# Sixteen experts written out one after the other, against two written out and seven turns of a register loop

## The chip, the cores and the metric

The kernel runs on one core of a Trainium2 chip. The metric is the device time of one execution in microseconds. Three runs of the kernel before gave 4692.52, 4688.94 and 4680.14 us; their median is 4688.94 us.

## The reference

Two layers of a transformer-like trunk work on 128 prompt tokens and 1024 sample tokens. In each layer a group of mixers (attention, two kinds of linear attention) is followed by an expert-choice mixture of experts. All of it is in 32-bit floats. The change touches the mixture of experts alone:

```python
def expert_choice_ffn(xm, l, W):
    aff = jax.nn.softmax((xf @ W['w_router'][l]).astype(jnp.float32), axis=-1)
    cap = EC_CAPACITY * t // N_EXPERTS
    gate, idx = lax.top_k(aff.T, cap)
    xe = xf[idx]
    h = jax.nn.silu(jnp.einsum('ecd,edf->ecf', xe, W['w_e1'][l])) * jnp.einsum('ecd,edf->ecf', xe, W['w_e3'][l])
    ye = jnp.einsum('ecf,efd->ecd', h, W['w_e2'][l]) * gate[..., None].astype(xm.dtype)
    out = jnp.zeros_like(xf).at[idx.reshape(-1)].add(ye.reshape(-1, d))
```

There are 16 experts a layer. Each takes the 128 sample tokens and the 16 prompt tokens that like it best (144 columns), and has three weight matrices of 1024 x 1024.

## The kernel before, in words

The program is a row of stages for each layer: `front` (modulation and input projection), `scan` (the mixers), `mixer_output` (output projection, router), `experts`; after the second layer a last residual. Between two stages all engines meet at a barrier. Inside a stage each engine has a stream of instructions of its own, written out by hand, and the streams are held together by semaphores.

In `experts` (line 2345) every engine has a function `body(e, s, first)` for expert `e` and buffer half `s`, and the helper `turns(eng, body)` at line 2389 calls it for all 16 experts. It is a Python loop, so that each engine's stream holds every expert written out, with all numbers of `e` (semaphore counts, addresses) as constants. One turn of it, by engine:

- SP (SyncE) loads the weights. An expert is cut in 8 slices `j` of 128 hidden columns, each with three transfers of 512 KB (lines 2406 to 2408), into a ring of 4 buffers. It waits at line 2405 until the slice of four before has been used (`w_used`). After slice 1 it also loads the row of affinities for the expert after next (line 2412).
- PE (TensorE) makes for each slice the up products (line 2491: 16 matmuls in the program, each two passes on the chip) and one slice later the down products (line 2499: 8 matmuls). Between them stand the turning of the expert's output of before (lines 2466, 2470), of the next expert's input (lines 2456, 2458), and the selection matmuls for the expert after next (lines 2477, 2478).
- ACT (ScalarE) applies the activation to half of each slice's product (line 2539), and copies part of the down products out at the end (line 2543).
- DVE (VectorE) multiplies the two halves (line 2638), ranks the tokens for the expert after next, scales the next input and the last output (lines 2599 to 2611), and copies its part of the down products out (line 2660).
- POOL (GpSimd) gathers the next expert's tokens and adds the last expert's output to memory with indirect transfers (lines 2423, 2431).

The order on each engine is that of the source; no planner changes it. The last things in PE's turn are the selection matmuls and `down_products(KF - 1)`; the first of the next turn is `up_products(0)`, behind a wait for its input (`xT_done`, line 2503) and one for its weights (`w_in`, line 2486).

Of the kernel before, what the change touches and what calls it, by code (L numbers as in the profile page):

```python
# [49 lines left out]
E_N = 16  # L50
# [2294 lines left out]
def experts(nc, T, B, l):  # L2345
# [11 lines left out]
    with stage(nc, "ffn", l) as st:  # L2357
# [30 lines left out]

        def turns(eng, body):

            for e in range(E_N):
                body(e, e % 2, e == 0)

        with st.block() as block:
            @block.sync
            def _(sp):
                for e, to in enumerate((row0, row)):
                    sp.dma_start(to[:], T["affT"][e:e + 1, :].to_broadcast([P, ROWS])).then_inc(row_in, 16)

                def body(e, s, first):  # L2400
                    for j in range(KF):
                        r = j % RING
                        c = slice(j * P, (j + 1) * P)

                        sp.wait_ge(w_used[r], e * PER + j // RING + 1)
                        sp.dma_start(w1[:, r], T["w_e1"][l, bass.ds(e, 1), :, c].rearrange("a (k p) n -> p (a k) n", p=P)).then_inc(w_in[r], 16)
                        sp.dma_start(w3[:, r], T["w_e3"][l, bass.ds(e, 1), :, c].rearrange("a (k p) n -> p (a k) n", p=P)).then_inc(w_in[r], 16)
                        sp.dma_start(w2[:, r].rearrange("p k n -> p (k n)"), T["w_e2"][l, bass.ds(e, 1), c, :].rearrange("a p n -> p (a n)")).then_inc(w_in[r], 16)
                        if j == 1:

                            sp.wait_ge(ranked, e + 3)
                            sp.dma_start(row[:], T["affT"][bass.ds(e + 2, 1), :].to_broadcast([P, ROWS])).then_inc(row_in, 16)
                turns(sp, body)
                sp.wait_ge(row_in, 16 * (E_N + 2) + 1)

            @block.gpsimd
            def _(pool):
# [21 lines left out]
                def body(e, s, first):  # L2439
# [4 lines left out]
                    if not first:  # L2444
                        scatter(e - 1)
                turns(pool, body)
                scatter(E_N - 1)
                pool.wait_ge(gathered, l * ((E_N + 1) * 32) + (E_N + 1) * 32)

            @block.tensor  # L2450
            def _(pe):
# [31 lines left out]
                def body(e, s, first):  # L2483
# [38 lines left out]
                    pick(e + 2)  # L2522
                    down_products(KF - 1)
                turns(pe, body)
                turn_y(E_N - 1, 0)
                turn_y(E_N - 1, 1)
# [299 lines left out]
```

## Time and profile before

| what | value |
|---|---|
| median of three runs | 4688.94 us |
| the profiled execution: its own time | 4692.52 us |
| the profiled execution: span of its instructions | 4690.7 us |
| TensorE busy | 4015.4 us (86%) |
| VectorE busy | 2181.9 us (47%) |
| the two expert stages, from the first product to the last | about 1467 to 2290 us and 3777 to 4619 us |
| transfers | 836.27 MB, mean 178 GB/s |

The profile is one execution, 3.58 us above the median. Spans are from the first instruction. PE stands for matmuls, PEld for the weight loads that go with them; the two overlap. A letter q behind an engine's name marks what its sequencer does (waits, issues of transfers) without the engine.

### The profile page before, as it was taken

To read this page: it belongs to the slowest core of one execution; us is meant where nothing else is said; L and a number is where in the kernel's file an instruction comes from. 1 tells how busy PE (TensorE), PEld (TensorE's weight loads), DVE (VectorE), ACT (ScalarE), POOL (GpSimd) and SP (SyncE) were. 2 spreads that over 40 slices of the span, in tenths; PEclk is the share of its full clock that TensorE was granted. 3 is DMA by queue.
4 is the path that set the end of the run, shared out by engine and by line. 5 is a ranking of instruction groups with operands and counts; after the bars stand their busy time and mean duration, and the time that the engine had idled before them with its cause. 6 is when DMAs were issued, how large, how long until landed. Compare 5 with 4: busy or idle time off the path is not lost. (4 is left out here: it accounts for less than half of the span.)

```text
span 4690.7 us, 81486 instructions
## 1 busy us (share of the span) xinstructions
PE 4015.4 (86%) x34010; PEld 3138.1 (67%) x34010; DVE 2181.9 (47%) x4932; ACT 970.1 (21%) x1898; POOL 1050.0 (22%) x1092
## 2 busy tenths in 40 slices
PE   4999867887695999999779996787876789999994
PEld 3444446666455999999744444566663489999994
DVE  3334054555465445444453432645545554445444
ACT  1233134333110000000033322433331100000001
POOL 0035034444120010001030540444422100010003
PEclk8999987778896999999989998877888889999997
DMA  7456343331426999999663744233215289999995
GB/s 256 169 208 214 121 109 73 74 65 30 163 77 198 281 270 276 273 279 271 190 230 136 263 159 105 61 73 74 47 35 183 98 236 272 280 270 276 277 274 183
DMA packets 822555, 836.27 MB, mean 178 GB/s; under 512 B 91976, under 2 KB 667528, under 8 KB 816044
## 3 DMA queue, kind: packets, MB, share of 16 engines
q1 hardware_dynamic: 740716, 711.23, 50.8%
q10 hardware_dynamic: 69856, 80.89, 5.1%
q0 software_dynamic: 11616, 38.94, 3.7%
q8 instruction: 269, 4.41, 0.4%
q14 instruction: 98, 0.80, 0.1%
HBM read 698.83 MB, written 132.10 MB: 177 GB/s over the span
## 5 line engine op out<-in xcount | busy, mean ns | idle before, releaser
L2491 PE MATMUL ffn_hb<-ffn_xT,ffn_w 128*128 128x144 f32 x8192 | 1058.0, 288 | 13.4 <-DMA ffn_w<-in_w_e 6.8
L2491 PEld LDWEIGHTS ffn_hb<-ffn_xT,ffn_w 128*128 128x128 f32 x8192 | 1028.5, 191 | 16.2 <-DMA ffn_w<-in_w_e 7.4
L509 PE MATMUL front_acc<-front_w,front_xmT 128*128 128x512 f32 (+2 forms) x2304 | 880.2, 542 | 17.5 <-DVE front_xmT L768 17.5
L509 PEld LDWEIGHTS front_acc<-front_w,front_xmT 128*128 128x128 f32 x2304 | 438.9, 193 | 445.5 <-issue 419.0
L2499 PE MATMUL ffn_acc<-ffn_hT,ffn_w 128*128 128x144 f32 x4096 | 547.9, 287 | 0.0
L2499 PEld LDWEIGHTS ffn_acc<-ffn_hT,ffn_w 128*128 128x128 f32 x4096 | 519.2, 190 | 0.8
L2539 ACT ACTIVATE ffn_en<-ffn_hb 128x144 f32<-128x144 f32 x256 | 74.3, 290 | 1483.6 <-PE ffn_hb L2491 1477.6
L2423 POOL DMA_INDIRECT ffn_xe<-scratch_xhat,ffn_g_idx x34 | 34.5, 1014 | 1376.8 <-DVEq L2593 1376.8
L2638 DVE TENSOR_TENSOR ffn_hT<-ffn_en,ffn_hb 128x144 f32<-128x144 f32 x256 | 77.7, 304 | 529.2 <-ACT ffn_en L2539 528.4
L2215 PE MATMUL mixer_acc<-mixer_wout,mixer_oT 128*128 128x512 f32 x576 | 253.2, 598 | 0.0
L2562 DVE TENSOR_SCALAR_CACHE_REDUCE ffn_junk<-ffn_row,ffn_pair 128x128 f32<-128x128 f32 (+2 forms) x324 | 245.5, 758 | 6.3 <-DVE ffn_yp L2611 4.9
L1775 POOL TENSOR_TENSOR scan_prod<-scan_Tb,scan_NB 128x30 f32<-128x30 f32 (+5 forms) x300 | 182.8, 609 | 193.7 <-POOLq L1792 171.0
L1334 PE MATMUL scan_ring<-x_res 128*128 128x512 f32 (+1 forms) x400 | 186.2, 600 | 42.3 <-ACT x_res L1635 30.2
L1931 DVE TENSOR_REDUCE scan_top<-x_res 128x1 f32<-128x1152 f32 (+1 forms) x72 | 88.8, 1233 | 245.7 <-ACT x_res L1639 222.8
L579 POOL TENSOR_TENSOR x_res<-x_res,front_wc 128x1536 f32<-128x1536 f32 x18 | 75.3, 4186 | 556.3 <-DMA x_res<-scratch_proj 556.3
L2215 PEld LDWEIGHTS mixer_acc<-mixer_wout,mixer_oT 128*128 128x128 f32 x576 | 109.5, 193 | 130.9 <-issue 130.9
L2561 DVE TENSOR_SCALAR_CACHE_REDUCE ffn_junk<-ffn_row,ffn_pair 128x128 f32<-128x128 f32 (+6 forms) x252 | 187.3, 743 | 4.4
L1334 PEld LDWEIGHTS scan_ring<-x_res 128*128 128x128 f32 x400 | 80.5, 227 | 142.9 <-ACT x_res L1635 76.3
L1777 POOL TENSOR_TENSOR scan_Tb<-scan_Tb,scan_prod 128x30 f32<-128x30 f32 (+5 forms) x300 | 163.9, 546 | 23.5
L1315 PE MATMUL scan_ring<-x_res 128*128 128x64 f32 x1168 | 153.4, 290 | 0.9 <-ACT x_res L1662 0.9
L1315 PEld LDWEIGHTS scan_ring<-x_res 128*128 128x128 f32 x1168 | 151.1, 209 | 1.4 <-ACT x_res L1662 1.2
L1756 POOL TENSOR_TENSOR scan_PM<-scan_la,ids_sb 128x2048 f32<-128x2048 f32 (+1 forms) x10 | 33.2, 3323 | 508.0 <-PE scan_pA L1206 261.8
(322 smaller groups left out, 5333.9 us busy)
## 6 DMA issues: line engine op xcount, KB each, us to landing
ffn_w<-in_w_e SPq DMA_DIRECT2D x768, 512.0 KB, 6.4
x_res<-in_w_mod SPq DMA_DIRECT2D x40, 1024.0 KB, 5.7
x_res<-scratch_proj SPq DMA_DIRECT2D x36, 768.0 KB, 6.1
scratch_proj<-front_out ACTq DMA_DIRECT2D x90, 256.0 KB, 2.2
ffn_row<-scratch_affT SPq DMA_DIRECT2D x36, 576.0 KB, 6.3
front_w<-in_w_in ACTq DMA_DIRECT2D x8, 2048.0 KB, 11.2
scan_qk<-scratch_qkv SPq DMA_DIRECT2D x16, 1024.0 KB, 10.1
scratch_qkv<-x_res SPq DMA_DIRECT2D x18, 768.0 KB, 3.4
```

Source lines behind the costliest of these rows:

```text
L509: mm = pe.matmul(acc[:, U % 2, 0:size], xmT[:, k, t * P:(t + 1) * P], w[:, n % 2, k, 0:size], start=k == 0, stop=k == KD - 1)
L1315: mm = pe.matmul(b[:, P:P + VD], probT[:, k * P:(k + 1) * P], kv[:, h % 2, KEYS_W + (j0 + k) * VD:KEYS_W + (j0 + k + 1) * VD], start=k == ...
L1334: mm = pe.matmul(ring[:, i % 2, 0:size], qT[:, n % 4, :], kv[:, h % 2, k0 + at:k0 + at + size], start=True, stop=True)
L1775: pool.tensor_tensor(x, wide(Tb[:, 0:i, i], n), NB[:, i + 1:32, i].unsqueeze(1).to_broadcast([P, i, n]), ALU.mult).then_inc(own, step())
L1777: pool.tensor_tensor(Tb[:, 0:i, i + 1:32], Tb[:, 0:i, i + 1:32], x, ALU.add).then_inc(own, step())
L1931: dve.tensor_reduce(top[:, c], prob[:, n % 2, 0:w], AX.X, ALU.max).then_inc(own, step())
L2215: mm = pe.matmul(acc[:, t % 2, n * 512:(n + 1) * 512], oT[:, t % 2, k, :], wout[:, k, n * 512:(n + 1) * 512], start=k == 0, stop=k == KD - 1)
L2491: mm = pe.matmul(hb[:, b, i * CAP:(i + 1) * CAP], w[:, r, k, :], xT[:, s, k, :], start=k == 0, stop=k == KD - 1)
L2499: mm = pe.matmul(part(c), w2[:, r, c, :], hT[:, b, :], start=j == 0 and c % PER_BANK == 0, stop=j == KF - 1, skip_group_check=True)
L2561: dve.tensor_scalar(junk[:, 0:a - lo], row[:, lo:a], mine, 0.0, ALU.is_ge, ALU.add, accum_out=counts[:, t, 0:1]).then_inc(own, step())
L2562: dve.tensor_scalar(junk[:, a - lo:hi - lo], row[:, a:hi], mine, 0.0, ALU.is_gt, ALU.add, accum_out=counts[:, t, 1:2]).then_inc(own, step())
L2638: dve.tensor_tensor(hT[:, b, :], en[:, b], hb[:, b, CAP:2 * CAP], ALU.mult).then_inc(h_done, 1)
```

## The change

`turns` no longer writes 16 experts out. The experts 0 and 1 are still written out, with constants; the other 14 become a loop that each engine runs by itself, with a counter `i` in a register: seven turns (`i` from 1 to 7) of two experts each (`i * 2` and `i * 2 + 1`). The loop closes with an addition and a compare-and-branch on each engine, taken six times in a layer. Every number that depends on `e` is worked out from the register by instructions of the sequencer.

```diff
         def turns(eng, body):
 
-            for e in range(E_N):
-                body(e, e % 2, e == 0)
+            body(0, 0, True)
+            body(1, 1, False)
+            with eng.Fori(1, E_N // 2) as i:
+                for s in range(2):
+                    body(i * 2 + s, s, False)
```

Line numbers behind `turns` grow by 3. In the loop of one layer PE has 466 matmuls of the program, 32 register instructions, 12 waits that stand alone and 60 waits that compare with a register; SP has 50 transfers and 39 register instructions; ACT has 21, DVE 49 and POOL 7 register instructions. A row named ISA below is such a register instruction that holds several sums in one.

First PE, at the border between two experts, before: `ffn_hb` is the bank of the up products, `ffn_acc` that of the down products, `ffn_trp` takes the selection and small transposes, `ffn_tr` the large ones.

```order
L2499 MATMUL ffn_acc<-ffn_hT,ffn_w_0 128x144 x8
L2477 MATMUL ffn_trp<-ffn_pair,ffn_sel 128x2 x8
L2478 MATMUL ffn_trp<-ffn_pair,ffn_sel 16x2
L2499 MATMUL ffn_acc<-ffn_hT,ffn_w_0 128x144 x8
L2491 MATMUL ffn_hb<-ffn_xT,ffn_w_0 128x144 x16
L2466 MATMUL ffn_tr<-masks_sb,ffn_yT 128x128 x8
```

The same border after, where the loop closes. After the branch PE goes on with the piece below it.

```order
L2502 MATMUL ffn_acc<-ffn_hT,ffn_w_0 128x144 x8
L2478 REGISTER_ALU
L2480 MATMUL ffn_trp<-ffn_pair,ffn_sel 128x2 x8
L2481 MATMUL ffn_trp<-ffn_pair,ffn_sel 16x2
L2499 REGISTER_ALU
L2502 MATMUL ffn_acc<-ffn_hT,ffn_w_0 128x144 x8
L2393 REGISTER_ALU
L2393 COMPARE_AND_BRANCH
```

The head of the loop on PE, to which the branch goes back:

```order
L2393 ISA
L2489 ISA
L2494 MATMUL ffn_hb<-ffn_xT,ffn_w_0 128x144 x16
L2467 ISA
L2469 MATMUL ffn_tr<-masks_sb,ffn_yT 128x128 x8
```

The matmuls are the same and in the same order; new are the register instructions between them and the branch.

SP, the loads of slices 0 and 1 of an expert, before:

```order
L2406 DMA ffn_w_0<-in_w_e 128x8x128
L2407 DMA ffn_w_0<-in_w_e 128x8x128
L2408 DMA ffn_w_0<-in_w_e 128x1024
L2406 DMA ffn_w_0<-in_w_e 128x8x128
L2407 DMA ffn_w_0<-in_w_e 128x8x128
L2408 DMA ffn_w_0<-in_w_e 128x1024
L2412 DMA ffn_row<-scratch_affT 128x1152
```

And at the head of SP's loop after:

```order
L2393 ISA
L2409 ISA
L2409 DMA ffn_w_0<-in_w_e 128x8x128
L2410 DMA ffn_w_0<-in_w_e 128x8x128
L2411 DMA ffn_w_0<-in_w_e 128x1024
L2409 ISA
L2409 DMA ffn_w_0<-in_w_e 128x8x128
L2410 DMA ffn_w_0<-in_w_e 128x8x128
L2411 ISA
L2411 DMA ffn_w_0<-in_w_e 128x1024
L2414 REGISTER_ALU
L2415 ISA
```

The transfers stand in the same order, with one or two register instructions ahead of each slice.

## Rows read from the trace of the kernel before

**Rows 1.** The page: busy time by engine, and the last chain by engine.
```profile
PE 4015.4 (86%) x34010; PEld 3138.1 (67%) x34010; DVE 2181.9 (47%) x4932; ACT 970.1 (21%) x1898; POOL 1050.0 (22%) x1092
...
q8 instruction: 269, 4.41, 0.4%
...
POOL 1%; DMA 0%; issue 0%; POOLq 0%; SPq 0%; ACT 0%
```

**Rows 2.** Stretches of 50 us in the expert stage: busy us and counts, clock.
```profile
core 0: us, PE busy (x) PEld busy (x) DVE busy (x) ACT busy (x) POOL busy (x), PEclk, DMA share, GB/s
1517.00:1567.00 50.00, 50.00 (x417) 49.60 (x415) 23.14 (x76) 3.15 (x10) 4.76 (x4) 1.00 0.95 273
...
2217.00:2267.00 50.00, 50.00 (x416) 49.60 (x415) 25.38 (x83) 2.86 (x9) 4.83 (x4) 1.00 0.95 272
```

**Rows 3.** Who waited on PEld from 1492 to 2290 us: total, times, longest.
```profile
PEld ffn_trp L2458 <- issue: 2.5, 15, 0.2
```

**Rows 4.** Transfers from 1492 to 2290 us: queues (packets, MB, share), then issues.
```profile
q8 instruction: 52, 0.85, 0.5%
...
ffn_row<-scratch_affT SPq DMA_DIRECT2D x15, 576.0 KB, 6.3
...
ffn_xp<-scratch_xhat,ffn_g_idx POOLq DMA_INDIRECT x15, 4.2
```

**Rows 5.** Timeline of PEld at the border between experts 1 and 2.
```profile
1576.79 2.03 PEld L2499 LDWEIGHTS ffn_acc<-ffn_hT,ffn_w 128*128 128x128 f32 x16
1578.75 1.88 PEld L2477 LDWEIGHTS ffn_trp<-ffn_pair,ffn_sel 128*128 128x128 f32 x16
...
1580.77 2.01 PEld L2499 LDWEIGHTS ffn_acc<-ffn_hT,ffn_w 128*128 128x128 f32 x16
1582.72 3.99 PEld L2491 LDWEIGHTS ffn_hb<-ffn_xT,ffn_w 128*128 128x128 f32 x32
```

**Rows 6.** The wait that stands alone ahead of up_products(0), in 1580 to 1592 us.
```profile
L2486 PEldq EVENT_SEMAPHORE  x1: 51/51/51, 1580.8 to 1580.8; - x1
```

**Rows 7.** All transfers of the execution: the small load of the scan.
```profile
scan_beta<-scratch_gates SPq DMA_DIRECT2D x16, 8.0 KB, 2.2
```

**Rows 8.** Timeline of PE where it sat idle, in the scan and in the mixer stage.
```profile
1076.25 1.10 PE L1361 MATMUL scan_pA<-scan_E,masks_sb 128*128 128x512 f32 x2 [2.18 <-DVE scan_A L1820]
...
3571.04 1.97 PE L2192 MATMUL mixer_ring<-masks_sb,mixer_o 128*128 128x128 f32 x8 [3.90 <-DVE mixer_o L2268]
```

**Rows 9.** Clock around these two (columns as in rows 2).
```profile
3570.90:3574.20 3.30, 3.16 (x10) 2.43 (x11) 2.36 (x3) 1.75 (x3) 0.00 (x0) 0.50 0.00 0
3574.30:3585.00 10.70, 10.70 (x26) 4.75 (x25) 7.81 (x10) 1.50 (x4) 5.58 (x6) 1.00 0.15 49
1070.00:1085.00 15.00, 12.12 (x251) 9.71 (x243) 14.84 (x17) 3.97 (x10) 2.05 (x2) 1.00 0.11 27
```

**Rows 10.** Timelines of ACT and DVE at the same border as rows 5.
```profile
1583.04 0.83 ACT L2543 ACTIVATE ffn_yT<-ffn_acc 128x432 f32<-128x432 f32 x2 [5.64 <-PE ffn_acc L2499]
1586.96 0.29 ACT L2539 ACTIVATE ffn_en<-ffn_hb 128x144 f32<-128x144 f32 x1 [3.09 <-PE ffn_hb L2491]
...
1583.04 0.61 DVE L2660 COPY ffn_yT<-ffn_acc 128x432 f32<-128x432 f32 x1 [1.82 <-PE ffn_acc L2499]
1587.28 0.30 DVE L2638 TENSOR_TENSOR ffn_hT<-ffn_en,ffn_hb 128x144 f32<-128x144 f32 x1 [3.63 <-ACT ffn_en L2539]
```

**Rows 11.** SP's queue around the border, and line 2408 over the whole execution.
```profile
1579.06 0.38 SPq L2406 DMA_DIRECT2D ffn_w<-in_w_e  x1
1579.48 0.58 SPq L2407 DMA_DIRECT2D ffn_w<-in_w_e  x1
1580.11 2.52 SPq L2408 DMA_DIRECT2D ffn_w<-in_w_e  x1
1583.03 0.37 SPq L2406 DMA_DIRECT2D ffn_w<-in_w_e  x1
...
DMA to landing us min/median/max: 5.6/7.9/9.6
```

## The prediction, made before the changed kernel had run

> **What bounds the kernel now.** I read the page first. PE is busy for 86% of the span and no other engine for half of it, and the chain that ended last covers only some per cent (the last residual), so it says nothing on the stage that changes [rows 1]. Next come stretches of 50 us in the expert stage: PE is busy for 50.00 of 50.00 us at a granted clock of 1.00, from the second expert to the last [rows 2]. The waits say the same from the other side: from 1492 to 2290 us the only idle time on PEld is 15 times 0.2 us (2.5 us in all) [rows 3]. So PE sets the pace of this stage, and the stage is full. Two things follow. Nothing that the change takes away elsewhere can be given back in time. And each microsecond in which PE's sequencer has nothing to issue, beyond what it issued ahead, is added in full, since PE has no idle time to catch up with. Transfers come close behind: the DMA engines are busy for 0.95 at 273 GB/s, but at PE's pace, not above it.
>
> **The change part by part.** What engines compute and move stays as it is. New are (a) a taken branch backwards on each engine, (b) the register instructions, (c) waits that compare with a register, and less is (d) the length of the program.
>
> (a) The loop has seven turns, so its branch is taken six times a layer, 12 times in all, on each engine. The question is where the code at the head of the loop comes from. The profile shows code being loaded: queue q8 made 269 packets of 4.41 MB [rows 1], which is 16.4 KB each, and 4.41 MB over 68,020 matmuls and weight loads is 65 bytes for one instruction, so q8 carries PE's code, about 256 instructions a packet. In the stretch 1492 to 2290 us it made 52 packets [rows 4], one in 15.3 us, and PE and PEld ran 833 in 50 us [rows 2], 256 in 15.4 us: code is loaded once per use, in step with execution. A turn of two experts is 100 us of that, so about 6.6 packets or 107 KB. From this I take that the head of the loop is no longer at hand when the branch goes back 107 KB, and has to be loaded while PE's sequencer stands.
>
> How long it stands: the packet itself took 0.5% of 16 engines over 798 us, 63.8 us for 52 packets, 1.23 us each [rows 4]. The time from issue to landing is not shown for it. The nearest row is a small load from memory, 8 KB, with a median of 2.2 us [rows 7]; with a part of the longer packet on top I take 2.7 us. The ends are 0 (the code is still there) and 6.3 us, the landing of a 576 KB row in the same stage [rows 4].
>
> The cover is what PE's sequencer has issued ahead. The wait that stands alone before up_products(0) ran at 1580.8 us [rows 6], and the first weight load behind it began at 1582.72, while the 16 passes of down_products(7) ran from 1580.77 [rows 5]: the sequencer was 1.9 us ahead. Exactly these 16 passes stand before the branch. The branch, the addition and two register instructions at the loop's head come on top, and I put them at 0.2 us together, four times the 0.05 us of a sequencer's wait [rows 6]. So a taken branch leaves PE idle for 2.7 + 0.2 - 1.9 = 1.0 us, and 12 of them cost 12 us. With the ends of the load it is 0 (0.2 us is below the cover) and 6.3 + 0.2 - 1.9 = 4.6 us, 55 us in all.
>
> The clock can add to that. An idle time of 2.18 us in the scan left it at 1.00 over the whole stretch; one of 3.90 us in the mixer stage was followed by 3.3 us at 0.50, the lower level of 1.2 GHz, and then 1.00 again [rows 8, 9]. At half speed these 3.4 us lose 1.7 us. A stall of 1.0 us is on the safe side; at the upper end, 4.6 us, the clock's loss makes it 6.3 us, 76 us in all.
>
> The Trainium skill has a rule on this (Runtime: NRT & Kernel Launch, Instruction fetch mechanics): code is prefetched in sequence only, in blocks of 16 KiB, and a taken branch whose target is outside the current window of two blocks forces a fetch before execution goes on, for which reason kernels prefer full unrolling. The packets of 16.4 KB agree; the stall no run here shows. The same section gives TensorE a memory of 128 KiB for code, which is more than the 107 KB of a turn: by that figure alone the head could stay, and the sum would be 0.
>
> On the other engines the same load falls into idle time. ACT's copies end at 1583.87 us and its next instruction waits for PE until 1586.96 (3.09 us idle); DVE's copy ends at 1583.65 and its next starts at 1587.28 (3.63 us idle) [rows 10]. With 2.7 + 0.2 us both are back in time, and what they make first (the product for down_products(0)) is needed only after the up products of a second slice, some 4 us later [rows 5]. POOL's gather for the next expert has most of an expert's 51 us. On SP, a slice's weights are asked for when the slice of four before is used, and needed two up and two down products later, 2 x 3.99 + 2 x 2.03 = 12.0 us [rows 5]; the third transfer is issued 1.05 us after the first and lands 7.9 us (median) or 9.6 us (maximum) later [rows 11], which leaves 3.0 or 1.3 us. SP itself is free for 0.4 us between two slices here and for longer otherwise [rows 11]. A code load of 2.7 us at SP's branch is thus covered by the median, and late by some 1 us at worst. Cost taken: 0, end 12 us.
>
> (b) PE gets 32 register instructions in 100 us. At 0.05 to 0.2 us each they take 1.6 to 6.4 us of its sequencer, which shows no sign of being short: the standing waits of 51 ns cost no gap [rows 3, 6], and 16 selection passes went out in 1.88 us as fast as any [rows 5]. Cost 0 while the 1.9 us of lead hold. What it costs without that cover: 14 experts x 2 layers x 16 x 0.05 to 0.2 us, 22 to 90 us. DVE has 49 in 100 us with half of its time idle, SP 39, beside transfers that land with 3 us to spare. Cost 0.
>
> (c) All waits compare for the same events; a wait with a register may only be looked at by the sequencer itself, not further on. The events for PE (product of the slice before, weights, input) are there before the sequencer arrives, or PE would idle today. Cost 0; the far end is that of (b).
>
> (d) The program is shorter by 12 experts a layer. Code loading takes 0.4% of the DMA engines and goes on at the same rate, since each turn loads its code again. Gain 0.
>
> The sum is 12 us on the profiled execution's own time, 4692.52 + 12 = 4704.5 us. That execution was 3.6 us above the median of its kernel, so against the median it is 4701 us (+0.26%). About 0.3% (14 us) is what a measurement of this kernel can tell from no change.
>
> **The rivals.**
> - *The head of the loop is at hand.* PE's memory for code keeps a turn of 107 KB, or the lead of 1.9 us covers the load: 4689 us. For it speaks that 0.2 us of added instructions alone stay hidden; against it that code was loaded once for every use in the straight program, which is also what a memory would do that keeps nothing.
> - *The load is slow, and slower than before results.* Place: PE at the 12 taken branches. Landing in this stage is slow: 4.2 us for the gather of 16 rows [rows 4]. Then a branch leaves 4.2 + 0.2 - 1.9 = 2.5 us, 30 us in all, 4719 us; if the idle time reaches the point between 2.18 and 3.90 us where the clock falls, 1.7 us more each, 50 us in all, 4739 us. It decides from a load of 2.9 us on, where 12 stalls pass 14 us. For it: DMA engines busy for 0.95; against it: the packet itself took only 1.23 us among them.
> - *Register instructions or register waits break PE's lead.* If PE's queue had to be empty before each, the price is (b)'s end, 90 us, 4780 us. Against it: a standing wait is executed 1.9 us ahead with a full queue behind it.
> - *Faster.* Only if less code traffic freed something; PE is full, so I see none: 4670 us at best.
>
> **How the numbers follow.** Forecast (load partly covered, 4701 us) 0.34; head at hand (4689) 0.20; slow load (4719 to 4739) 0.32; broken lead (4780) 0.10; faster 0.04. The forecast and the head at hand are within 0.3%: same 0.54. The slow load and the broken lead are slower: 0.42. Faster: 0.04. The range runs from 4684 us (head at hand, less the spread of the runs) to 4750 us, over the slow load with a falling clock; outside are most of the broken lead, the upper end of 76 us (4765 us) and the faster case.
>
> **What would show it.** Right: on PE in the expert stages six gaps of about 1 us a layer, 100 us apart, each before the first up products, put down to issue, and 50.00 of 50.00 us in stretches without one; q8's packets in the stage about as many as before, with one more at each branch; the clock still 1.00. ACT and DVE show no new idle time that PE waits for. Wrong: no gap at all (head at hand); gaps over 2 us with the clock falling behind them (slow load); gaps of 0.1 to 0.3 us spread over every slice (broken lead); or PE waiting for ffn_w, which would put the cost on SP.

## The result: 82 us slower, and the profile after

The changed kernel takes 4768.19 us (median), the kernel before 4685.99 us in the runs taken beside it: 1.0173 times as long, 95% interval 1.0153 to 1.0192. The forecast was 4701 us, the range ended at 4750 us. Its two ingredients were the right ones, twelve taken branches on PE and the load of the code behind them, but each cost 6.8 us and not 1.0.

The page of the changed kernel, with the busy times, the code loads of PE and the up products (out, in, shapes, count, busy us, mean ns, idle time before and what ended it):

```profile
PE 4044.5 (85%) x34010; PEld 3165.8 (66%) x34010; DVE 2192.2 (46%) x4932; ACT 970.5 (20%) x1898; POOL 1049.8 (22%) x1092
...
q8 instruction: 295, 4.83, 0.4%
...
L2494 PE MATMUL ffn_hb<-ffn_xT,ffn_w 128*128 128x144 f32 x8192 | 1087.1, 293 | 63.8 <-issue 51.3
...
L2502 PE MATMUL ffn_acc<-ffn_hT,ffn_w 128*128 128x144 f32 x4096 | 549.1, 288 | 0.0
```

The same group of the kernel before:

```profile
L2491 PE MATMUL ffn_hb<-ffn_xT,ffn_w 128*128 128x144 f32 x8192 | 1058.0, 288 | 13.4 <-DMA ffn_w<-in_w_e 6.8
```

These two rows hold the whole loss. The matmuls are as many as before [rows 1]; the up products have 63.8 us of idle time before them where they had 13.4, and 51.3 us of it are ended by nothing but issue; they are busy 29.1 us longer. Together that is 79.5 us more, and the span grew by 78.7 us (4690.7 to 4769.4). The down products hardly changed (549.1 us after 547.9). PE loaded 295 packets of code where it was 269 [rows 1], although the program is shorter by 24 experts.

Where the idle time is, in the changed kernel. First stretches of the expert stage (PE, PEld, DVE, ACT, POOL busy; clock; DMA share; GB/s), then the waits on PE from 1492 to 2340 us (us in total, times, longest):

```profile
1617.00:1667.00 50.00, 50.00 (x416) 49.60 (x415) 23.28 (x77) 3.15 (x10) 4.84 (x4) 1.00 0.94 270
1667.00:1717.00 50.00, 45.74 (x363) 45.32 (x362) 22.02 (x70) 2.86 (x9) 4.84 (x4) 0.97 0.85 241
1717.00:1767.00 50.00, 50.00 (x416) 49.60 (x415) 24.18 (x80) 2.87 (x9) 4.83 (x4) 1.00 0.95 273
1767.00:1817.00 50.00, 45.62 (x355) 45.01 (x354) 19.11 (x61) 2.86 (x9) 4.83 (x4) 0.93 0.81 232
```

```profile
PE ffn_hb L2494 <- issue: 25.8, 6, 4.5
```

Stretches without a branch are as full as before [rows 2]. Six times a layer PE stands for 4.3 us, and nothing else is waited for. The timeline of PEld at the first of these places, and the sequencer's instructions of line 2393 (the loop) in one layer, minimum, median and maximum in ns:

```profile
1679.44 2.01 PEld L2502 LDWEIGHTS ffn_acc<-ffn_hT,ffn_w 128*128 128x128 f32 x16
1685.92 5.64 PEld L2494 LDWEIGHTS ffn_hb<-ffn_xT,ffn_w 128*128 128x128 f32 x32 [4.47 <-issue]
```

```profile
L2393 PEldq ALU_OP  x6: 32/32/32, 1679.5 to 2238.0; - x6
L2393 PEldq COMPARE_BRANCH  x6: 5858/6154/6362, 1679.6 to 2238.1; - x6
L2393 PEldq FUSED_REGOPS  x6: 50/50/53, 1685.7 to 2244.5; - x6
```

The branch begins at 1679.6 us, when the sequencer has issued the 16 down passes ahead of it, whose weight loads run from 1679.44 to 1681.45, and ends 6.1 us later; 0.3 us after that the first weight load starts. A seventh branch of each layer, which is not taken, takes 83 ns, and on DVE, with the same loop, the 14 branches, taken or not, take 50 to 74 ns:

```profile
L2393 DVEq COMPARE_BRANCH  x14: 50/56/74, 1682.6 to 4705.1; - x14
```

So the branch instruction as such is cheap, taken or not. On PE something has to come from memory. The queues in two stretches of the first branch (packets, MB, share of 16 engines) show when. From 1679.56 to 1682.9 us only the weights move:

```profile
q1 hardware_dynamic: 1922, 1.02, 117.3%
```

From 1682.9 to 1684.2 us there is one packet of code among them:

```profile
q1 hardware_dynamic: 259, 0.44, 102.0%
q8 instruction: 1, 0.02, 5.5%
```

5.5% of 16 engines over 1.3 us is 1.14 us for that packet. The branch's 6.1 us are thus about 3.4 us until it starts, 1.1 us in which it moves and 1.5 us until PE goes on.

The rest is the clock. Around the same place:

```profile
1681.60:1686.90 5.30, 1.04 (x9) 0.97 (x9) 0.61 (x1) 0.83 (x2) 0.00 (x0) 1.00 1.13 319
1686.90:1690.40 3.50, 3.50 (x18) 3.50 (x17) 0.00 (x0) 0.00 (x0) 0.00 (x0) 0.51 0.86 252
1690.40:1695.00 4.60, 4.60 (x40) 4.52 (x40) 2.14 (x8) 0.29 (x1) 1.01 (x1) 1.00 0.01 4
```

After the 4.3 us without a matmul the granted clock fell to 0.5, the 1.2 GHz level, for 3.5 us, in which PE made 18 matmuls; the 4.6 us behind it hold 40. The same holds at all 12 branches: after 4.0 to 4.5 us of idle time the first 32 passes of the up products take 5.6 to 7.2 us, where they take 4.1 to 4.2 us at full clock. This is what makes the up products 29.1 us longer, 2.4 us for each of the 12 branches.

### The profile page after: what moved, and what is told of

It reads as the page before. It is cut to its first block and busy times, and to the rows that moved or that the text cites. A ratio compares the mean times of both kernels' runs of the same rounds, so it can differ in the third digit from the quotient of the medians.

```text
span 4769.4 us, 84116 instructions
## 1 busy us (share of the span) xinstructions
PE 4044.5 (85%) x34010; PEld 3165.8 (66%) x34010; DVE 2192.2 (46%) x4932; ACT 970.5 (20%) x1898; POOL 1049.8 (22%) x1092
## 5 line engine op out<-in xcount | busy, mean ns | idle before, releaser
L2494 PE MATMUL ffn_hb<-ffn_xT,ffn_w 128*128 128x144 f32 x8192 | 1087.1, 293 | 63.8 <-issue 51.3
L2494 PEld LDWEIGHTS ffn_hb<-ffn_xT,ffn_w 128*128 128x128 f32 x8192 | 1056.3, 196 | 69.3 <-issue 53.8
L2502 PE MATMUL ffn_acc<-ffn_hT,ffn_w 128*128 128x144 f32 x4096 | 549.1, 288 | 0.0
```

Of the source, the lines that this page charges most:

```text
L2494: mm = pe.matmul(hb[:, b, i * CAP:(i + 1) * CAP], w[:, r, k, :], xT[:, s, k, :], start=k == 0, stop=k == KD - 1)
L2502: mm = pe.matmul(part(c), w2[:, r, c, :], hT[:, b, :], start=j == 0 and c % PER_BANK == 0, stop=j == KF - 1, skip_group_check=True)
```

## The experiments

**Which engine.** Theory A: PE's taken branches are the whole cost. Theory B: the register instructions and waits on other engines carry a part. One kernel has only PE written out, one has only PE looped.

```diff
         def turns(eng, body):
+            if eng.engine == nc.tensor.engine:   # the other run: != in place of ==
+                for e in range(E_N):
+                    body(e, e % 2, e == 0)
+                return
             body(0, 0, True)
```

> Only PE is written out straight; SP, ACT, DVE and POOL keep their loops. Theory A (PE's taken branches, 12 of about 6.1 us with 4.3 us of idle PE each, and the lower clock behind them, are the whole cost): no gap on PE before the up products, the time of the kernel before within 0.3%, about 4686 us. Theory B (register instructions and register waits on the other engines or later weights carry a part of the 82 us): 4700 us or more, with PE waiting for h_done, xT or ffn_w.

> Only PE has the loop; the other four engines are written out. Theory A: the whole loss is here, 4768 us within 10 us, twelve branches of 5.9 to 6.4 us on PE's sequencer. Theory B: part of the loss goes, under 4750 us.

Measured: with PE written out 4683.89 us, 0.9997 times before (0.9986 to 1.0007). With only PE looped 4768.43 us, 1.0174 times before (1.0154 to 1.0194), the loss of the full change. The page of the first has before's row again, and the second's branches on PE are those of the change:

```profile
L2498 PE MATMUL ffn_hb<-ffn_xT,ffn_w 128*128 128x144 f32 x8192 | 1057.8, 288 | 13.7 <-DMA ffn_w<-in_w_e 7.1
```

```profile
L2397 PEldq COMPARE_BRANCH  x14: 83/6018/6190, 1683.6 to 4702.9; - x14
```

Theory B falls: the loops of the four other engines, with all their register instructions and register waits, cost nothing that can be measured. These two runs do not part PE's branches from PE's own register instructions and register waits; the run with the hint, below, does.

**How many branches.** PE gets four experts written out and three turns of four, so that its branch is taken 4 times in the program.

```diff
+            if eng.engine == nc.tensor.engine:
+                for e in range(4):
+                    body(e, e % 2, e == 0)
+                with eng.Fori(1, E_N // 4) as i:
+                    for s in range(4):
+                        body(i * 4 + s, s % 2, False)
+                return
```

> PE has four experts written out and three turns of four experts, so its branch is taken 4 times in the program and not 12; the other engines keep their loops. Theory A: 4 gaps of about 4.3 us and 82/12 = 6.8 us a branch with the clock, 27 us above before, 4713 us. Theory C' (the cost grows with the length of the turn, since all of it is loaded again): the four branches take much over 6.1 us each, over 4725 us.

Measured: 4714.83 us, 1.0066 times before (1.0046 to 1.0086), where A said 4713 us. The four branches take 6.1 to 7.0 us:

```profile
L2394 PEldq COMPARE_BRANCH  x6: 83/6130/7002, 1887.5 to 4636.9; - x6
...
L2501 PE MATMUL ffn_hb<-ffn_xT,ffn_w 128*128 128x144 f32 x8192 | 1067.8, 290 | 34.4 <-issue 18.2
```

18.2 us of idle time and 9.8 us more of busy time on 4 branches are 7.0 us each. The cost goes with the number of branches and not with the length of a turn.

**Is it the load of the code at the head?** One instruction at the top of each turn names the coming branch and its target to PE's sequencer.

```diff
-            with eng.Fori(1, E_N // 2) as i:
+            hint = eng.engine == nc.tensor.engine
+            with nc.Fori(1, E_N // 2, engines=bass.OrderedEngineSet([eng.engine]), hint_back_edge=hint) as i:
```

> As the changed kernel, but at the head of each turn PE has one more instruction that names the branch ahead and its target, so that the code there can be loaded before the branch is reached. Theory A (the 6.1 us are the load of the code at the head of the loop, begun only at the branch): the branch takes well under 2 us, no idle PE, 4686 to 4695 us. Theory C (the branch is slow for another reason, such as an empty queue that it waits for or the refilling of the whole code memory): still 4 us or more a branch, 4750 us or more.

Measured: 4681.38 us, 0.9992 times before (0.9981 to 1.0003): the loss is gone. All of PE's register instructions and register waits are still there, so they cost nothing that can be measured either. The branches of one layer, and all queues from 1670 to 2300 us:

```profile
L2394 PEldq COMPARE_BRANCH  x6: 221/223/262, 1680.9 to 2205.6; - x6
```

```profile
q1 hardware_dynamic: 213570, 157.25, 85.3%
q0 software_dynamic: 4224, 14.16, 9.9%
```

There is no row of q8: once in the loop, PE loads no code at all. In the changed kernel the same stretch has 51 packets, more than one for each 256 instructions:

```profile
q8 instruction: 51, 0.84, 0.6%
```

That was more than theory A asked for: the head was not loaded earlier, it was never lost. The first turn shows where the two kernels part. Both load six packets in the 100 us behind its head (at 1574.6 us in the changed kernel, 1576.1 us with the hint). They come at the same times behind the head (the first at 12.0 and 11.5 us, the sixth at 89.2 and 88.6), so the hint did not work by moving the loop. Then the changed kernel loads one more between 1674 us and its branch at 1679.56, which by its order is the code behind the loop, and after the branch the head again. The kernel with the hint loads neither. The row of the changed kernel for 1674 to 1679.56 us:

```profile
q8 instruction: 1, 0.02, 1.2%
```

So PE keeps a whole turn as long as nothing is loaded beyond it. Hence theory D: PE holds about 8 packets of code, one of them loaded ahead, and a turn of 1781 instructions (868 matmuls, 868 weight loads and 45 instructions of the sequencer in the trace), a little under 7 packets long, lies over 8 of them; so the head is pushed out just before it is wanted, and once that is so, each load pushes out the one needed next. Theory F, on which the prediction rested: nothing is kept.

**How long a turn may be.** Two kernels leave a part of the up products out; the loads stay.

```diff
-                            for k in range(KD):
-                                mm = pe.matmul(..., start=k == 0, stop=k == KD - 1)
+                            for k in range(6):        # the other run: 2
+                                mm = pe.matmul(..., start=k == 0, stop=k == 5)
```

> The same with 6 of 8 input blocks: a turn of about 1525 instructions, 6 packets. Theory D: 6 or 7 packets and the one ahead still fit, branch 0.1 to 0.3 us, no packets in the loop. Theory F: about 6 us each.

> As the changed kernel, but the up products take only 2 of the 8 input blocks (6 of 8 matmuls are left out), so that a turn of PE has about 1013 instructions (4 packets of code) in place of 1781 (7 packets); loads are unchanged, and the time is not to be compared. Theory D (PE keeps about 8 packets of code and the turn of 7, with the one loaded ahead, just does not fit): the taken branch takes 0.1 to 0.3 us and q8 makes no packet inside the loops. Theory F (nothing is kept behind the running code, so that any branch back over more than two packets loads its target): still about 6 us each, and q8 goes on at one packet for 256 instructions.

The branches of the first layer, with the seventh that is not taken, at 1525 instructions a turn and at 1013:

```profile
L2393 PEldq COMPARE_BRANCH  x7: 83/215/241, 1656.0 to 2204.6; - x7
```

```profile
L2393 PEldq COMPARE_BRANCH  x7: 76/208/241, 1654.9 to 2194.7; - x7
```

Both are at 0.2 us, and neither shows a packet of q8 from 1660 to 2190 us. F falls.

**The same work, the loop moved by some places.** The strongest test leaves every instruction and moves only where in a packet the loop begins: at place 0 the turn ends at place 1781 of 1792, in the seventh packet; at 11 at the last place of it; at 12 its last instruction, the branch, lies in an eighth; at 40 the last 29 do.

```diff
-            with eng.Fori(1, E_N // 2) as i:
+            slot = {eng.engine: 0} if eng.engine == nc.tensor.engine else None   # 11, 12, 40
+            with nc.Fori(1, E_N // 2, engines=bass.OrderedEngineSet([eng.engine]), head_slot=slot) as i:
```

> All the work of the changed kernel; only the place of PE's loop in memory is moved, so that its first instruction stands at the start of a packet of code. The 1781 instructions of a turn then lie in exactly 7 packets (1792 places) and not in 8. Theory D: the branch takes 0.1 to 0.3 us, q8 makes no packets in the loop, 4686 us within 0.3%. Theory F, or a memory smaller than 8 packets: 6 us a branch and 4768 us.

> The same at place 11: the turn ends at place 1792, the last of the seventh packet. Theory D with the edge at exactly 7 packets: branch 0.2 us, no packets in the loop, unless the branch at the very end of a packet already calls the next one.

> The same at place 12: the last instruction, the branch itself, lies in an eighth packet. Theory D: branch about 6.1 us and 9 packets a turn.

> The kernel of the aligned run with one number changed: PE's loop begins at place 40 of a code packet and not at place 0, so that its 1781 instructions end at place 1821 and lie in 8 packets, not 7. Theory D (PE keeps 8 packets in all, one of them the next in sequence): the head is gone at every turn, branch about 6.1 us, 9 packets a turn, 4768 us. Theory E (the aligned run was fast for another reason, such as the padding or the branch over it): fast again, 4689 us.

| loop begins at | time | branches of one layer, ns | code packets in the execution |
|---|---|---|---|
| 0 | 4689.12 us; 1.0010 (0.9998 to 1.0021) | 207 to 235 | 189 |
| 11 | 4690.47 us, one run | 207 to 235 | 189 |
| 12 | 4697.44 us, one run | 207 to 235, one of 7587 | 198 |
| 40 | 4758.28 us; 1.0144 (1.0127 to 1.0161) | 5592 to 6278 | 297 |

The rows behind it, from place 0 and place 40:

```profile
L2394 PEldq COMPARE_BRANCH  x6: 207/208/235, 1692.7 to 2217.4; - x6
```

```profile
L2394 PEldq COMPARE_BRANCH  x6: 5592/5801/6278, 1680.0 to 2238.6; - x6
```

All four kernels have one more branch of PE, over the padding ahead of the loop, so neither it nor the padding makes the difference. At place 0 the kernel is 5 us above the runs of before beside it, at place 40 it is 69 us above them: forty places decide over some 64 us. Each of the slow branches goes with 9 more packets: 297 are 12 x 9 more than 189, and the one slow branch of place 12 makes 198. D holds, and the expectation for place 12 was wrong in its number: one slow branch in twelve and not all of them. A reading that fits, though no run shows it: PE enters the eighth packet there only with the branch itself, and is mostly gone before anything is pushed out for the ninth.

Where the changed kernel itself begins its loop is not on record; within a turn its packets come about 3 us earlier than at place 40 (11, 28, 42 us behind the head in the second turn, against 13, 33, 45), which by 15.4 us a packet puts its head some 50 places later still (an estimate), and so its turn over 8 packets too.

**Why a load takes 6 us and not 2.7.** Only one block in eight of each weight slice is loaded, and PE uses it eight times; the matmuls are as many. The lines below show one of the three weights.

```diff
-                        sp.dma_start(w1[:, r], T["w_e1"][l, bass.ds(e, 1), :, c]...)
+                        sp.dma_start(w1[:, r, 0:1], T["w_e1"][l, bass.ds(e, 1), 0:P, c]...)
...
-                                mm = pe.matmul(hb[...], w[:, r, k, :], xT[:, s, k, :], ...)
+                                mm = pe.matmul(hb[...], w[:, r, 0, :], xT[:, s, k, :], ...)
```

> As the changed kernel, but of each weight slice only one block of eight is loaded (64 KB in place of 512 KB) and PE uses that block eight times, so that the DMA engines are nearly idle in the expert stage while PE does as many matmuls. Theory G (the 6.1 us of a branch are mostly queueing behind the weight loads): the branch falls to 2 to 4 us. Theory H (they are the fixed path of a code load): 5.5 to 6.1 us, with the packet itself at about 1 us.

The branches of one layer; then the queues in the first two pieces of the first branch, 1677.11 to 1678.1 us and 1678.1 to 1679.2 us:

```profile
L2393 PEldq COMPARE_BRANCH  x6: 3358/3466/3582, 1677.1 to 2211.3; - x6
```

```profile
q1 hardware_dynamic: 227, 0.10, 38.2%
```

```profile
q8 instruction: 1, 0.02, 5.5%
```

The packet again moves for about 1 us (5.5% of 16 engines over 1.1 us), but it starts some 1.0 us after the branch, not 3.4. So 2.6 us of the 6.1 are a wait behind the weight loads, and 3.5 us remain on engines that are nearly idle. The up products of this run and a stretch around a branch:

```profile
L2494 PE MATMUL ffn_hb<-ffn_xT,ffn_w 128*128 128x144 f32 x8192 | 1057.1, 288 | 27.0 <-issue 20.5
```

```profile
1670.00:1700.00 30.00, 28.33 (x234) 27.92 (x234) 10.66 (x35) 1.99 (x6) 4.83 (x4) 1.00 0.35 86
```

PE is idle for 1.7 us a branch (20.5 / 12). At ten of the 12 branches, with 1.52 to 1.85 us of idle time, the clock stays at 1.00 behind it. At the first two of the second layer, with 1.92 and 2.00 us, it falls for 3.5 us, and the first 32 passes take 5.85 us in place of 4.2:

```profile
3989.60:3993.10 3.50, 3.50 (x17) 3.50 (x16) 0.00 (x0) 0.00 (x0) 0.00 (x0) 0.51 0.02 5
```

```profile
3988.66 5.85 PE L2494 MATMUL ffn_hb<-ffn_xT,ffn_w 128*128 128x144 f32 x32 [1.92 <-issue]
```

This one run took 4699.87 us, 16 us above before. That is near the cost that the prediction had put on the change, but it is not the cost of the branches alone: their idle time and the two falls are about 24 us, and the light loads give some back elsewhere, as the 6.8 us that before's products waited for weights are gone.

## Why the prediction was wrong, by its own steps

- **What bounds the stage.** Right. PE had no idle time [rows 2, 3], and all that the branches cost was added.
- **How often.** Right: six branches a layer, twelve in all. Four of them cost a third.
- **How long the load takes.** This is the step that failed: 2.7 us predicted, 6.1 us measured for the branch with its load (5858 to 6362 ns). The value came from an 8 KB load in the scan [rows 7], where the weights do not fill the DMA engines, and was used for a stage in which they are busy for 0.95. On nearly idle engines a branch takes 3.5 us, so 0.8 us of the miss are the row's choice and 2.6 us the load on the engines. The same stage had a small transfer of its own, the gather at 4.2 us [rows 4]; it stood in the text, and was left to a rival, the slow load, with a chance of 0.32 against the forecast's 0.34. What came is that rival's sign, gaps over 2 us with the clock falling behind them; only its price, 4719 to 4739 us, was too low.
- **The cover.** Right: 1.9 us predicted; 16 down passes from 1679.44, the branch at 1679.6, the next load at 1685.92. With the measured time the step's own formula gives 6.1 + 0.2 - 1.9 = 4.4 us, and 4.3 were measured (the 6.1 us hold the branch itself, so part of the 0.2 is counted twice).
- **The clock.** The mechanism was named and its price too low: 1.7 us for a fall, 2.4 us measured on the mean (29.1 / 12). At an idle time of 1.0 us it was not counted; at 4.3 us it came with every branch. The text put the point where the clock falls between 2.18 and 3.90 us; with light loads it fell in this stage after 1.92 and 2.00 us, though not after 1.85 us here nor after 2.18 us in the scan [rows 8, 9], so the length of the idle time alone does not decide. The text's upper end, 4.6 us idle and 6.3 us with the clock, is almost the measured 4.3 and 6.8. The error was to give it little chance and to end the range at 4750 us.
- **Why the head is not at hand.** Right in effect, wrong in its reason. "Code is loaded once per use" says nothing of what is kept, since straight code uses nothing twice. PE's memory has room for the whole turn; the head was lost by the place at which the loop began. The turn was put at 100 us and 107 KB; without stalls it takes 105 us, and its 1781 instructions of 64 bytes are 114 KB. The Trainium skill (Runtime: NRT & Kernel Launch, Instruction fetch mechanics) gives TensorE 128 KiB and calls the memory a queue with a window of two blocks: the first figure agrees with these runs (7 packets and one ahead), the second does not, as branches back over 4 to 7 packets took 0.2 us.
- **Register instructions and waits (b, c), the other engines.** Right: 0.9997 times before with PE straight, and 0.9992 with PE's own in place and its head not lost. A load on the other engines, which the text took as hidden, did not even happen: their branches take 40 to 74 ns. That their turns are short enough to be kept would fit; no run tests it.
- **Shorter program (d).** Gain 0 was right. Its reason, that each turn loads its code again, holds only where the head is lost; with the head kept the packets fell from 269 to 187 and that brought nothing either.

## What to carry to other kernels

A loop on PE, when PE is full, costs nothing if its turn stays in PE's code memory, and a whole load from memory at each taken branch if it does not: here nothing, or 5.8 us a turn at place 40 (69 / 12) and 6.8 us in the changed kernel. Read the sequencer's own branch instruction in the trace, and the packets of the code queue inside the loop; none at all is what one wants, and here either the hint or the alignment gave it. By these runs the alignment helps only a turn that fits in 7 packets. And take the latency of a transfer from a row of the stage in which it will run, not from the smallest transfer in the trace.

## What the runs showed of the hardware that I had not expected

- PE kept its loop code over six turns without loading a packet when the turn lay in 7 packets of 256 instructions (places 0 and 11), and loaded all of it again in each turn, 9 packets, when it lay in 8 (place 40). With the hint it loaded none.
- The loop's taken branch takes 0.2 us on PE when no code is loaded, 0.04 to 0.07 us on the other engines, 3.4 to 3.8 us on PE when the head is loaded over DMA engines that are nearly idle, and 5.6 to 7.0 us over busy ones.
- Idle times of 4.0 to 4.5 us on PE were each followed by the 1.2 GHz level for some us, those of 1.92 and 2.00 us too, and ten of 1.52 to 1.85 us were not.
